# Low halves of the weights in place of the raw block, three slots of high halves, pair loops written out, probabilities normalised ahead of the split

**Profiler page.** One profiled execution on the slowest core, in us unless ns is written; L12 is line 12 of the kernel. 1 busy time (PEld: TensorE's weight loads), 2 busy tenths in 40 slices (PEclk: granted clock), 3 DMA queues, 4 the chain that ended last, 5 costly groups with the idle time before them and its releaser, 6 DMA issues.

```text
span 2476.6 us, 43076 instructions
## 1 busy us (share of the span) xinstructions
PE 2391.9 (97%) x16192; PEld 2340.3 (94%) x16192; DVE 1391.8 (56%) x2324; ACT 1039.9 (42%) x1813; POOL 71.6 (3%) x110
## 2 busy tenths in 40 slices
PE   7999999899999999999999999998999999999998
PEld 7999998789999999999999999987899999999998
DVE  5666666665554545456656666566555455544443
ACT  5344355553433333333343443556433333333332
POOL 0010000000000000000000100000000000000000
PEclk9999999999999999999999999999899999999999
DMA  7334553223444444445553435532234444444453
GB/s 256 115 105 142 180 196 122 89 91 113 146 152 147 146 147 151 146 153 182 188 198 111 145 128 180 185 104 85 94 120 153 145 151 148 145 154 145 153 193 121
DMA packets 97125, 360.65 MB, mean 146 GB/s; under 512 B 11376, under 2 KB 11376, under 8 KB 96128
## 3 DMA queue, kind: packets, MB, share of 16 engines
q1 hardware_dynamic: 85824, 312.51, 37.7%
q0 software_dynamic: 9840, 43.02, 4.8%
q10 hardware_dynamic: 1296, 2.67, 0.3%
HBM read 341.59 MB, written 20.50 MB: 146 GB/s over the span
## 4 chain that ended last, share of the span: by engine, by line
PE 83%; DVE 9%; ACT 4%; issue 3%; DMA 0%; DVEq 0%; POOL 0%; ACTq 0%; POOLq 0%
PE main L1421 75%; PE side L1421 7%; DVE w_lo L379 3%; ACT w_hi L983 1%; ACT probs L1140 1%; PE side L1425 1%; ACT tc L1180 1%; DVE ta L394 1%; DVE small L697 0%; DVE probs L692 0%; DMA x_first<-in_x_pairs 0%; DVE sums L394 0%; DVE probs L719 0%; DVE q_a L394 0%; DVE ta L507 0%
## 5 line engine op out<-in xcount | busy, mean ns | idle before, releaser
L379 DVE TENSOR_TENSOR w_lo<-raw,w_hi 128x512 fp32r<-128x512 f32 x1192 | 822.1, 701 | 970.7 <-ACT w_hi L983 962.2
L983 ACT ACTIVATE w_hi<-raw 128x512 fp32r<-128x512 f32 x1192 | 739.9, 629 | 1019.3 <-PE main L1421 1006.7
L1421 PE MATMUL main<-xg_hi,w_hi 128*128 128x320 f32 x3488 | 1108.8, 318 | 32.5 <-DVE w_lo L379 25.6
L1421 PE MATMUL main<-xg_lo,w_hi 128*128 128x320 f32 x3488 | 1091.1, 313 | 0.0
L1421 PE MATMUL main<-xg_hi,w_lo 128*128 128x320 f32 x3488 | 1090.2, 313 | 0.0
L1421 PEld LDWEIGHTS main<-xg_hi,w_hi 128*128 128x128 f32 x3488 | 667.6, 191 | 45.4 <-DVE sq_sum L422 15.6
L1421 PEld LDWEIGHTS main<-xg_lo,w_hi 128*128 128x128 f32 x3488 | 667.8, 191 | 2.0
L1421 PEld LDWEIGHTS main<-xg_hi,w_lo 128*128 128x128 f32 x3488 | 667.0, 191 | 0.0
L1421 PE MATMUL main<-branch_hi,w_lo 128*128 128x320 f32 x768 | 237.3, 309 | 0.0
L1421 PE MATMUL main<-branch_lo,w_hi 128*128 128x320 f32 x768 | 237.3, 309 | 0.0
L1421 PE MATMUL main<-branch_hi,w_hi 128*128 128x320 f32 x768 | 237.3, 309 | 0.0
(11 more groups left out here) (218 smaller groups left out, 1468.0 us busy)
## 6 DMA issues: line engine op xcount, KB each, us to landing
raw<-in_w_stream SPq DMA_DIRECT2D x596, 512.0 KB, 3.3
state<-in_state POOLq DMA_DIRECT2D x16, 512.0 KB, 4.8
out_state_s<-state POOLq DMA_DIRECT2D x16, 512.0 KB, 2.9
x_first<-in_x_pairs ACTq DMA_DIRECT2D x8, 320.0 KB, 15.0
w_pool<-in_w_pool POOLq DMA_DIRECT2D x2, 1024.0 KB, 9.7
cache_k<-in_cache_k POOLq DMA_DIRECT2D x2, 1024.0 KB, 5.5
cache_v<-in_cache_v POOLq DMA_DIRECT2D x2, 1024.0 KB, 8.6
out_k_window<-in_cache_k_tok POOLq DMA_DIRECT2D x2, 960.0 KB, 10.3
```

What stands on the lines that cost most here:

```text
L379: dve.tensor_tensor(w_lo[i][:, :], raw[s0 % 4][:, 512 * s:512 * s + 512], w_hi[i][:, :].bitcast(F32), ALU.subtract).then_inc(lo_ready, 1)
L983: act.activation(w_hi[i][:, :], raw[s0 % 4][:, 512 * s:512 * s + 512], ACT.Copy).then_inc(hi_ready, 1)
L1421: return pe.matmul(out, lhsT, rhs, start=start, stop=stop)
```

**Starting point.**

| what | value |
|---|---|
| time, median of 3 runs | 2471.39 us (2470.91 to 2476.7) |
| the profiled execution | 2476.7 us, its span 2476.6 us |
| TensorE products busy | 2391.9 us (97%), 16192 instructions |
| VectorE busy | 1391.8 us (56%) |
| ScalarE busy | 1039.9 us (42%) |
| mean granted TensorE clock | 0.980 |
| traffic | 360.65 MB, mean 146 GB/s; 256 GB/s in the first of 40 slices of the span |
| the chain that ended last | PE 83%, DVE 9%, ACT 4%, issue 3% |

**Computes.**

```python
h = rms_norm(x, norm_g)
proj = h @ w_in                       # q, k, v, z of the branches, and three merge gates
o_a = sink_attention(qb, kb, vb, q_pos, k_pos, sinks)    # sliding window
o_b, new_pool = multiscale_pool(b_u, pool_prev, start, w_pool, pool_scale)
o_c, new_S = gla_chunked(gq, gk, gv, log_a, gla_state)   # gated linear attention
...
branches = stack([o_a * silu(a_z), o_b * silu(b_z), o_c * silu(c_z)])
br = einsum('blnc,ncd->blnd', branches, w_branch)
merged = sum(sigmoid(gates) * br, axis=2)
y = x + merged @ w_out
```

**Patch.** The low half is written over the raw block, which has five slots now; the high halves have three slots of a whole block, and a load waits until TensorE has read both halves of the block that held the slot. The loops over the output pairs are written out in all engines, and the stream of loads is too. The probabilities are normalised at the start of a beat, ahead of its split, and no longer behind it. The diff is cut: the output projection's pair on VectorE and the calls on ScalarE are written out in the same way.

```diff
+RAWS, HIS = 5, 3
...
-        raw = [place(f"raw{i}", [P, 1024]) for i in range(4)]
-        w_hi = [place(f"w_hi{i}", [P, 512], F32R) for i in range(4)]
-        w_lo = [place(f"w_lo{i}", [P, 512], F32R) for i in range(4)]
+        raw0 = top[0]
+        raw = [place(f"raw{i}", [P, 1024]) for i in range(RAWS)]
+        w_lo = [place(f"w_lo{i}", [P, 1024], F32R, at=raw0 + 4096 * i) for i in range(RAWS)]
+        w_hi = [place(f"w_hi{i}", [P, 1024], F32R) for i in range(HIS)]
...
-            def split_lo(Q, s0):
+            def split_lo(Q):
 
                 for s in range(2):
-                    i = (2 * s0 + s) % 4
+                    half = slice(512 * s, 512 * s + 512)
                     dve.wait_ge(hi_ready, Q * 2 + (s + 1))
-                    dve.tensor_tensor(w_lo[i][:, :], raw[s0 % 4][:, 512 * s:512 * s + 512],
-                                      w_hi[i][:, :].bitcast(F32), ALU.subtract).then_inc(lo_ready, 1)
+                    dve.tensor_tensor(w_lo[Q % RAWS][:, half], raw[Q % RAWS][:, half],
+                                      w_hi[Q % HIS][:, half].bitcast(F32), ALU.subtract).then_inc(lo_ready, 1)
 
             def wait_step(l, name, k):
                 dve.wait_ge(step_done, N_STEPS * l + STEP_NO[(name, k)] + 1)
...
+            def vector_probs(l, beat):
+
+                for name, k in PROBS_AT.get(beat, ()):
+                    if name == "scores":
+                        prompt_probs(l, k)
+                    elif name == "sample_scores":
+                        sample_probs(l, k)
...
-                for name, k in PROBS_AT.get(beat, ()):
-                    if name == "scores":
-                        prompt_probs(l, k)
-                    elif name == "sample_scores":
-                        sample_probs(l, k)
...
+            def mix_pair(l, j):
+
+                Q0 = BEATS * l + IN_BEATS + 18 * j
+                G0 = GROUPS * l + 1 + N_IN + 6 * j
+                for n in range(3):
+                    for part in range(6):
+                        split_lo(Q0 + 6 * n + part + 2)
+                        if part == 3:
+                            dve.wait_ge(half_used, 2 * (Q0 + 6 * n + 4))
+                            dve.tensor_tensor(ta[:, :, :], group_psum(G0), two(rstd[:, :]),
+                                              ALU.mult).then_inc(main_free, 1)
+                    dve.wait_ge(half_used, 2 * (Q0 + 6 * n + 6))
+                    from_act()
+                    dst = tc if n == 0 else ta
+                    v.settle()
+                    dve.tensor_tensor(dst[:, :, :], group_psum(G0 + 1), tb[:, :, :],
+                                      ALU.mult).then_inc(main_free, 1)
+                    settle_group(G0 + 2 * n + 1)
+                    if n:
+                        tt(tc[:, :, :], tc[:, :, :], ta[:, :, :], ALU.add)
+                hi, lo = mg_hi[:, 2 * j:2 * j + 2, :], mg_lo[:, 2 * j:2 * j + 2, :]
+                v(dve.tensor_scalar(hi, tc[:, :, :], 1.0, None, ALU.mult))
+                v.settle()
+                v(dve.tensor_tensor(lo, tc[:, :, :], hi.bitcast(F32), ALU.subtract))
+                v.mark("merged", l, j)
...
-                        split_lo(0, 0)
+                        split_lo(0)
                         first_x(2)
                         first_x(3)
-                        split_lo(1, 1)
-                    split_lo(Q + 2, Q + 2)
+                        split_lo(1)
+                    vector_probs(l, beat)
+                    split_lo(Q + 2)
                     vector_part(l, beat)
...
-                with dve.Fori(0, 4) as i:
-
-                    v.loop, loop_given[0] = i * per_v, i * per_g
-                    mix_body(l, i, False)
...
+                for j in range(PAIRS):
+                    mix_pair(l, j)
...
-            def split_hi(Q, s0):
-                act.wait_ge(raw_in[s0 % 4], (Q - s0) * 4 + (16 * (s0 // 4) + 16))
+            def split_hi(Q):
+                act.wait_ge(raw_in[Q % RAWS], 16 * (Q // RAWS) + 16)
                 for s in range(2):
-                    i = (2 * s0 + s) % 4
-                    if 2 * s0 + s >= 4:
-
-                        act.wait_ge(half_used, Q * 2 + (s - 3))
-                    act.activation(w_hi[i][:, :], raw[s0 % 4][:, 512 * s:512 * s + 512], ACT.Copy).then_inc(hi_ready, 1)
+                    half = slice(512 * s, 512 * s + 512)
+                    if Q >= HIS:
+
+                        act.wait_ge(half_used, 2 * (Q - HIS) + s + 1)
+                    act.activation(w_hi[Q % HIS][:, half], raw[Q % RAWS][:, half], ACT.Copy).then_inc(hi_ready, 1)
...
-            def load(Q, s0):
-                if s0 >= 4:
-                    sp.wait_ge(lo_ready, Q * 2 - 6)
-                sp.dma_start(raw[s0 % 4][:, :], ins["w_stream"][bass.ds(Q, 1)].rearrange("a p n -> (a p) n")
-                             if not isinstance(Q, int) else ins["w_stream"][Q]).then_inc(raw_in[s0 % 4], 16)
-
-            for Q in range(4):
-                load(Q, Q)
-            total = BEATS * DEPTH
-            with sp.Fori(1, total // 4) as i:
-                for s in range(4):
-                    load(i * 4 + s, 4 + s)
-            for Q in range(total // 4 * 4, total):
-                load(Q, Q)
+            for Q in range(BEATS * DEPTH):
+                if Q >= RAWS:
+                    sp.wait_ge(half_used, 2 * (Q - RAWS) + 2)
+                sp.dma_start(raw[Q % RAWS][:, :], ins["w_stream"][Q]).then_inc(raw_in[Q % RAWS], 16)
...
-            def block_products(Q, s0, G, tiles, hi, lo, k0, first, last, narrow=False):
+            def block_products(Q, G, tiles, hi, lo, k0, first, last, narrow=False):
 
                 base = 2 * (G % 2)
                 for s in range(2):
-                    i = (2 * s0 + s) % 4
+                    wh, wl = w_hi[Q % HIS], w_lo[Q % RAWS]
                     pe.wait_ge(lo_ready, Q * 2 + (s + 1))
                     nk = 4 if narrow else 2
                     w = 128 if narrow else 256
                     for kk in range(nk):
                         k = k0 + nk * s + kk
                         for t in range(tiles):
-                            c = kk * w + t * P
+                            c = 512 * s + kk * w + t * P
                             out = main[:, base + t, 0:TOK]
                             st = first and s == 0 and kk == 0
                             sp_ = last and s == 1 and kk == nk - 1
-                            mm(out, w_hi[i][:, c:c + P], hi[:, k, :], st, False)
-                            mm(out, w_hi[i][:, c:c + P], lo[:, k, :], False, False)
-                            ins_ = mm(out, w_lo[i][:, c:c + P], hi[:, k, :], False, sp_)
+                            mm(out, wh[:, c:c + P], hi[:, k, :], st, False)
+                            mm(out, wh[:, c:c + P], lo[:, k, :], False, False)
+                            ins_ = mm(out, wl[:, c:c + P], hi[:, k, :], False, sp_)
...
+                Q = BEATS * l + IN_BEATS
+                G = GROUPS * l + 1 + N_IN
+                for j in range(PAIRS):
+                    for n in MIX_ORDER:
+                        wait_main(G, G - 1)
                         for part in range(4):
-                            b = 4 * jj + part
-                            if part == 3:
-                                wait_mark(pe, "merged", l, 0)
-                            block_products(i * 8 + (Q0 + b), Q0 + b, G0 + jj, 2, mg_hi, mg_lo, 4 * part,
-                                           part == 0, part == 3)
+                            block_products(Q, G, 2, xg_hi, xg_lo, 4 * part, part == 0, part == 3)
+                            Q += 1
+                        G += 1
+                        wait_main(G, G - 1)
+                        if n == BR_A and j == 0:
+                            wait_mark(pe, "branches", l, 0)
+                        for part in range(2):
+                            block_products(Q, G, 2, br_hi[n], br_lo[n], 4 * part, part == 0, part == 1)
+                            Q += 1
+                        G += 1
+                for j in range(PAIRS):
+                    wait_main(G, G - 1)
+                    for part in range(4):
+                        if j == 0:
+                            wait_mark(pe, "merged", l, 2 * part + 1 if part < 3 else PAIRS)
+                        block_products(Q, G, 2, mg_hi, mg_lo, 4 * part, part == 0, part == 3)
+                        Q += 1
+                    G += 1
```

More of the change, by code:

```diff
@@ L260, in trunk @@
         rms_psum = side[:, 0, 0:TOK]
-        raw_in = [sem(f"raw_in{i}") for i in range(4)]
+        raw_in = [sem(f"raw_in{i}") for i in range(RAWS)]
         hi_ready = sem("hi_ready")
@@ L306, in __init__ @@
             def __init__(self, e, s):
-                self.e, self.s, self.n, self.loop = e, s, 0, 0
+                self.e, self.s, self.n = e, s, 0
             def value(self):
-                return self.loop + self.n
+                return self.n
             def __call__(self, instruction):
```

(146 more changed lines are left out.)

**Predicted.** TensorE was taken to bound the kernel, leaving only roughly 85 us of idle time and lower-clock time to win. The terms summed to 46 us, cut to 42 us because some waits would move: 2429 us, range 2412 to 2456 us.

**Outcome.** The edit saved 1.3% of the run time.

The changed kernel takes 2440.53 us (median of 4 runs, 2438.76 to 2442.46) against 2471.56 us for the kernel before in the same comparison: 31.0 us less, a ratio of 0.9868 with a 95% interval of 0.9856 to 0.9879. It is faster, by three quarters of the forecast 42 us, and inside the range of 2412 to 2456 us.

The account below looks back on a forecast made before the run.

Parts of the forecast that it names:

- The waits for probabilities: TensorE's 12 waits for normalised probabilities, 30.5 us: with normalising ahead of the split, 26 us of them would go.
- Time at the lower clock: After each of twelve waits for probabilities, about seven products run slowly, 0.8 us; avoiding this gives 9 us (an estimate).
- Short waits: A third slot for high halves lets the split run one beat earlier: perhaps 8 us of the remaining short waits.
- The loops: Pair loops written out: the first layer's lose 4.5 us at full clock, 9 us for two layers, 5 taken.
- A fifth load at the start: At the start, a fifth load of 0.5 MB competes with the first activations and costs 2 us.
- The other side, late blocks: Loads wait for TensorE's reads; 60 of 596 delay it 1 us each, probability waits only move: about 2490 us; slower 0.03.

**Why the prediction was right in its direction and a third too large.**

The main cause of the 31 us is that the probabilities are normalised ahead of the beat's split, in which VectorE makes the low halves of a weight block, and not behind it: this alone, put into the kernel before, took it from 2473.98 to 2453.58 us, 20.4 us. Its worth depends on what it is added to: it was 17.4 us where the loops were written out already (2463.10 to 2445.72 us) and near 11 us where the deeper slots were in as well. Writing the loops out alone gave 10.9 us. The two together gave 28.3 us, and the deeper slots (five for raw blocks, three for high halves) bring the rest, some 3 to 6 us.

**The waits for probabilities: forecast 26 us less, measured 13.3 us less (30.5 to 17.2).** This is the term that was mis-sized, and it is why the sum was too large. The prediction took one wait of 2.79 us as typical, found that normalising could end when TensorE gets there, so counted nearly all of the twelve waits as gone (26 of 30.5 us), and took the split that is put behind the normalising as work that costs nothing. The trace of the changed kernel shows what it costs. The timeline from one pair's transposes to the next pair's last exponential (start us, us, engine, line, op), in the kernel before:

```profile
470.69 0.82 DVE L507 TENSOR_TENSOR ta<-main,rstd 128x640 f32<-128x640 f32 x1
...
470.80 1.51 PE L1425 MATMUL side<-const,probs 128*128 128x128 f32 x6 [3.76 <-DVE probs L720]
471.59 1.28 ACT L1057 ACT_TABLE_LOAD   x1 [3.14 <-DVE ta L507]
...
474.24 1.29 DVE L379 TENSOR_TENSOR w_lo<-raw,w_hi 128x512 fp32r<-128x512 f32 x2 [2.73 <-ACT w_hi L983]
...
477.17 0.69 DVE L692 SCALAR_TENSOR_TENSOR probs<-side,amask_p 128x512 f32<-128x512 f32 x1
...
481.64 0.19 ACT L1142 ACTIVATE small<-small 128x4 f32<-128x4 f32 x1
...
485.85 1.35 PE L1425 MATMUL side<-const,probs 128*128 128x128 f32 x6 [2.56 <-DVE probs L720]
```

and in the kernel after; the wait at the second transposes was 2.56 us and is 2.15 us now:

```profile
465.28 1.29 DVE L380 TENSOR_TENSOR w_lo<-raw,w_hi 128x512 fp32r<-128x512 f32 x2
...
465.39 1.33 PE L1386 MATMUL side<-const,probs 128*128 128x128 f32 x6 [2.83 <-DVE probs L721]
466.49 0.82 DVE L508 TENSOR_TENSOR ta<-main,rstd 128x640 f32<-128x640 f32 x1
...
467.39 1.28 ACT L1035 ACT_TABLE_LOAD   x1 [2.62 <-DVE ta L508]
...
470.04 1.29 DVE L380 TENSOR_TENSOR w_lo<-raw,w_hi 128x512 fp32r<-128x512 f32 x2 [2.73 <-ACT w_hi L961]
...
472.97 0.69 DVE L693 SCALAR_TENSOR_TENSOR probs<-side,amask_p 128x512 f32<-128x512 f32 x1
...
477.45 0.19 ACT L1120 ACTIVATE small<-small 128x4 f32<-128x4 f32 x1
...
478.88 0.28 DVE L721 TENSOR_SCALAR probs<-probs,small 128x128 f32<-128x128 f32 x1
479.20 1.29 DVE L380 TENSOR_TENSOR w_lo<-raw,w_hi 128x512 fp32r<-128x512 f32 x2
...
479.31 0.87 PE L1386 MATMUL side<-const,probs 128*128 128x128 f32 x3 [2.15 <-DVE probs L721]
```

The end of the chain did what was forecast: from the last exponential's start to the transposes it is 479.31 - 477.45 = 1.86 us, where it was 485.85 - 481.64 = 4.21 us, so 2.35 us shorter. But the split of 1.29 us now stands at 465.28, between the normalising of the pair before and the next piece of work (`ta`), which had begun at 470.69, ahead of the transposes. Counted from the start of the transposes, `ta` begins 1.10 us after it and not 0.11 us before, the table load of ScalarE 2.00 and not 0.79 us, the second split 4.65 and not 3.44 us, the masking of the next scores 7.58 and not 6.37 us, and the last exponential 12.06 and not 10.84 us. So 1.2 us of the 2.35 us are paid again at the head of the next pair's chain, and from transposes to transposes it is 13.92 us instead of 15.05 us: 1.13 us, the shorter wait and the time won at the clock together. Over both layers these stages lost 8.5 + 9.7 = 18.2 us, or 1.5 us for each of the twelve waits and not the 2.35 us seen at the end of the chain; 11.3 of the 18.2 us are idle time. The other pairs agree, and they show that the wait taken as typical was not. At eight of the twelve waits the way from the last exponential to the transposes had been 3.58 us and not 4.21 us, so moving the normalising could win 1.7 us there; and where the transposes are 17 to 21 us apart, the head of the next pair's chain took back 0.8 to 0.9 us of it in five of six cases (17.13 to 18.03 us and 13.72 to 14.56 us from transposes to last exponential). VectorE is not the busiest engine, but from pair to pair its order of work is a loop, and what is moved out of one link lands in the next. That the rest of the wait is latency is shown in part: with the transposes three beats behind the scores and not two it fell to 0.8 us, but TensorE then waited 13.6 us for PSUM banks and 11.1 us for ScalarE's copy of the transposed probabilities, and the kernel took some 5 us more, so how much of the 17.2 us can be won stays open.

**Time at the lower clock: forecast 9 us, measured about 7 us.** The busy time of TensorE between the first probabilities and the first branch product fell from 203.06 to 200.83 us and from 205.56 to 200.94 us, 6.9 us for the same products. Of these two and the four kernels that took the order, the loops and the slots apart, those with the old order have 202.0 to 205.6 us in this stretch, those with the new order 199.6 to 201.2 us. By its size the term was nearly right, in part by luck. It charged some seven slow products to each of the twelve waits, but TensorE also fell to the lower level (1.2 GHz) where it did not wait. From 524 to 573 us of the changed kernel, behind the last of these waits of the first layer, it is busy throughout and its mean granted clock is 0.86:

```profile
524.00:573.00 49.00, 49.00 (x339) 44.94 (x338) 21.94 (x51) 18.72 (x43) 0.00 (x0) 0.86 0.23 78
```

What takes the clock down there was not tried.

**Short waits: forecast 8 us, measured 7.8 us, but only in part by the third slot.** The waits for low halves without the one at the start fell from 9.9 to 4.7 us, and the 2.6 us for the sample queries went. With the loops alone written out those for low halves were 6.0 us already, so 3.9 us of the 7.8 us belong to the loops. With two slots for high halves in place of three, 3.0 us at low halves and the 2.6 us for the sample queries came back, and the time did not change clear of noise. The 5.5 us of waits for the level queries of the linear attention (`lev_q`) hardly moved in any kernel (5.4 to 5.9 us).

**The loops: forecast 5 us of 9, measured 10.9 us alone.** The prediction saw 4.5 us of idle time in the first layer's pair loops and took, without a reason, about half of what that makes for two layers. All of it was the loops: with them alone written out, the stages with the loops over the output pairs lost 4.9 and 4.8 us, and the first layer's output projection 1.7 us. In the kernel before, each of the pair loop's three returns left 1.26 to 1.5 us of idle time on TensorE.

**A fifth load at the start: forecast 2 us lost, measured next to nothing.** The first normalisation's product stands at 36.4 us instead of 36.3 us, and the start's long wait is 15.8 us instead of 15.7 us, although the first activations took 16.3 us to land instead of 15.0 us. At 40 us TensorE had begun 119 products instead of 120.

**The other side, late blocks: did not come.** ScalarE waited for blocks 11.4 us instead of 3.6 us, all of it in the first 40 us, and in no stage behind them did TensorE idle longer than before. The 2490 us that the prediction gave for this case does not follow from its terms: with 60 us lost at late blocks, the 26 us at the probabilities not won and the other 20 us of its sum won, it is 2471 + 60 - 20, over 2510 us.

Put together, the measured terms are 13.3 us of waits for probabilities, 6.9 us at the clock, 7.8 us of short waits and the 7.0 us that the loops gave beside them (10.9 - 3.9): 35.0 us, near the 35.9 us between the two profiled spans; between the medians it is 31.0 us. The forecast's sum of 46 us had 12.7 us too much at the probabilities.

**What to carry to other kernels.**

A move of work behind a critical step pays only what the next step of the same engine does not take back: follow the engine's order once around, from this consumer's start to the next one's, and price the move by the change of that period, not by the one gap. Where a stretch at full clock has idle time with no releaser at the rounds of a long hardware loop, take all of it as the loop's. And before a consumer is given a beat more, look at what it holds meanwhile: here a wait of 17.2 us became 13.6 us for PSUM banks and 11.1 us further down the same chain.

**What the runs showed of the hardware.**

A return to the head of a loop of 864 products cost TensorE 1.26 to 1.28 us with nothing to wait for; rounds of 192 products showed no such gap. Whether the length of the round decides was not tried by itself.

Fewer waits did not always mean a higher clock. In the second layer's input projection the changed kernel has 390.8 - 384.9 = 5.9 us of idle time at a granted clock of 0.97, and the kernel with the same order and loops but the old slots has 8.6 us of idle time (387.3 us, 378.7 us busy) at 0.99, so the one that waited less took 3.5 us longer there. The mean clock of the whole kernel was 0.983 to 0.984 in the changed kernel's runs and 0.984 to 0.987 in those of the other. And from 524 to 573 us of the changed kernel, with small products of the side steps between the others, the granted clock was 0.86 without any idle time. What sets this was not tried; it may be part of why the deeper slots gave little on top of the rest.
